# A decoder trunk on eight cores: the order of square roots, tile statistics, first loads and the pool product

### What does this kernel compute?

```python
h = rmsnorm(x, norm_g)
xa, ga, xb, gb, ma, mb = split(h @ w_in)       # widths 1024, 1024, 512, 512, 1024, 1024
xa = conv4(xa)                                 # causal, depthwise
r, i = sigmoid(heads(xa) @ w_a), sigmoid(heads(xa) @ w_x)      # 8 heads of 128
a = exp(-8 * r * softplus(-lam))
u = sqrt(1 - a * a) * (i * xa)
ya = scan(h_t = a_t * h_(t-1) + u_t) * silu(ga)
yb = scale * (grouped(window_mean(xb) - xb) @ w_pool) * silu(gb)  # windows 2, 4, 8, 16
m = sigmoid(ma) * (ya @ P_lru) + sigmoid(mb) * (yb @ P_pool)
x = x + m @ w_out
x = x + sigmoid(rmsnorm(x) @ w_pg) * (p @ w_pe)
y = rmsnorm(x)                                 # x: 16 x 2048 x 1024, f32
```

### What was edited?

On ScalarE the two square roots of an odd step come first in the step, ahead of the copy of the product xa, and the copy (xb) or tanh (gb) of the pool product comes ahead of the tanh of the gate products r and i. On TensorE, and in the order of the banks, the pool product moves from behind ma and mb to in front of r and i. The four row squares of tile 1 are taken two each in steps 1 and 2 (before: one each in steps 0 to 3), its statistics at step 3 (before 4), spread at step 4 (before 5), and its eight normalisations in steps 4 to 6 (before 5 to 7). The queue that loads the rows of x for this, and all that it loads behind them, waits until the first pool weights have landed; those weights, and all behind them on GpSimd's queue, wait for the sixth of the eight chunks of tile 0.

```diff
-    return 0 if t == 1 else 8 * (t - 1) - 2
-SQUARES = {stats_step(t) + h: 4 * t + h for t in range(1, NT) for h in range(4)}
-RSTD = {stats_step(t) + 4: t for t in range(1, NT)}
-SPREAD = {stats_step(t) + 5: t for t in range(1, NT)}
-NORMS = {5: [(1, i) for i in range(4)], 6: [(1, 4), (1, 5)], 7: [(1, 6), (1, 7)]}
+    return 8 * (t - 1) - 2
+SQUARES = {1: [4, 5], 2: [6, 7]}
+SQUARES.update({stats_step(t) + h: [4 * t + h] for t in range(2, NT) for h in range(4)})
+RSTD = {3: 1}
+RSTD.update({stats_step(t) + 4: t for t in range(2, NT)})
+SPREAD = {4: 1}
+SPREAD.update({stats_step(t) + 5: t for t in range(2, NT)})
+NORMS = {4: [(1, 0), (1, 1)], 5: [(1, i) for i in (2, 3, 4)], 6: [(1, i) for i in (5, 6, 7)]}
...
 # ring1: order of the banks; the TensorE block moves its products in the same way
             names.append(("ga", q - GLAG))
+        if q < NQ:
+            names.append(("xb", q // 2) if q % 2 == 0 else ("gb", q // 2))
         if 0 <= q - RLAG < NQ:
             names += [("r", q - RLAG), ("i", q - RLAG)]
         if 0 <= n < NQ:
             names += [("ma", n), ("mb", n)]
-        if q < NQ:
-            names.append(("xb", q // 2) if q % 2 == 0 else ("gb", q // 2))
...
 # SyncE's queue, behind the chunks of tile 0
+                e.wait_ge(d_xb[0], 16)
                 for i in range(4, 8):
                     load_xin(i)
...
 # GpSimd's queue
                 load_f(XA, d_xa[0])
+                e.wait_ge(d_xT0[5], 16)
                 load_f(XB, d_xb[0])
...
 # ScalarE, one step
+                    if q % 2 == 1 and q >= 3 and q <= NQ + 1:
+                        for i in (q - 3, q - 2):
+                            e.wait_ge(p_cl, i + 1)
+                            e.activation(out=be[i % 3], in_=be[i % 3], func=AF.Sqrt, scale=-1.0, bias=1.0).then_inc(a_sq, 1)
                     if q in SPREAD:
                         spread(SPREAD[q])
...
-                    if q % 2 == 1 and q >= 3 and q <= NQ + 1:
-                        for i in (q - 3, q - 2):
-                            e.wait_ge(p_cl, i + 1)
-                            e.activation(out=be[i % 3], in_=be[i % 3], func=AF.Sqrt, scale=-1.0, bias=1.0).then_inc(a_sq, 1)
                     if 0 <= p < NQ:
                         bank = filled1(e, "ga", p)
...
+                    if q < NQ and q % 2 == 0:
+                        bank = filled1(e, "xb", g)
...
+                    if q < NQ and q % 2 == 1:
+                        bank = filled1(e, "gb", g)
...
                     if 0 <= r < NQ:
                         sr = r % 8
                         bank = filled1(e, "r", r)
```

More of the change, by code:

```diff
@@ L363, in _ @@
                         store_wp(n + 2)
-                    if q in SQUARES and 8 <= SQUARES[q] < 4 * NT - 1:
-                        load_xin(SQUARES[q] + 1)
+                    for i in SQUARES.get(q, ()):
+                        if 8 <= i < 4 * NT - 1:
+                            load_xin(i + 1)
                     if j >= 1 and j + 1 < NT:
@@ L605, in _ @@
                         project("ga", p, w_f[:, GA + p % 8], hT[p // 8 % 3], 8)
+                    if q < NQ and q % 2 == 0:
+                        if q in (0, 4):
+                            e.wait_ge(d_xb[q // 4], 16)
+                        project("xb", g, w_f[:, XB + g % 4], hT[j % 3], 8)
+                    if q < NQ and q % 2 == 1:
+                        if q in (1, 5):
+                            e.wait_ge(d_gb[q // 4], 16)
+                        project("gb", g, w_f[:, GB + g % 4], hT[j % 3], 8)
                     if 0 <= r < NQ:
@@ L618, in _ @@
                         project("mb", n, w_m[:, 8 + n % 8], hT[n // 8 % 3], 8)
[L619 to L626, removed]
                     if q % 2 == 0 and 0 <= g - 1 < NQ // 2:
@@ L752, in _ @@
                         e.activation(out=thg[:], in_=bank[:], func=AF.Tanh, scale=0.5).then_inc(a_tg, 1)
+                    if q < NQ and q % 2 == 0:
+                        bank = filled1(e, "xb", g)
+                        if g >= 1:
+                            e.wait_ge(v_df, g)
+                            e.wait_ge(p_hb, g)
+                        e.activation(out=xbs[:, 15:T + 15], in_=bank[:], func=AF.Copy).then_inc(a_xb, 1)
+                    if q < NQ and q % 2 == 1:
+                        bank = filled1(e, "gb", g)
+                        if g >= 1:
+                            e.wait_ge(v_yb, g)
+                        e.activation(out=sgb[:], in_=bank[:], func=AF.Tanh, scale=0.5).then_inc(a_sg, 1)
                     if 0 <= r < NQ:
@@ L770, in _ @@
                         e.activation(out=be[r % 3], in_=ba[r % 3], func=AF.Square).then_inc(a_e2, 1)
-                    if q in SQUARES:
-                        square(SQUARES[q])
+                    for i in SQUARES.get(q, ()):
+                        square(i)
                     if 0 <= n < NQ:
@@ L779, in _ @@
                         e.activation(out=thb[:], in_=bank[:], func=AF.Tanh, scale=0.5).then_inc(a_tm, 1)
[L780 to L790, removed]
                     if q < NQ:
```

### What does the profiler show before the change?

The page is one execution under the profiler, slowest core; times in us unless marked ns, Lnnn a source line. Parts: engine busy times, 40 slices in busy tenths (PEclk is TensorE's granted clock), DMA queues, the critical chain, the costliest instruction groups (busy, mean ns, idle before and its releaser), DMA issues.

```text
span 1130.5 us, 19290 instructions; the slowest of 8 cores (1115.3 to 1130.5 us)
## 1 busy us (share of the span) xinstructions
PE 1046.6 (93%) x4954; PEld 479.9 (42%) x4954; DVE 831.4 (74%) x1171; ACT 715.2 (63%) x1133; POOL 403.3 (36%) x642
## 2 busy tenths in 40 slices
PE   0865799998999999999999999999989999999994
PEld 0332344443444444444444444444434444444442
DVE  2578789876778987787886888678325777777775
ACT  2776877866777776787777777666113555455553
POOL 6254535432443342425344342342002333333331
PEclk9986999999999999999999999999999999999998
DMA  9997434546427341331232211111753555555542
GB/s 203 210 168 137 117 94 112 145 57 149 135 71 102 123 132 57 94 112 57 88 113 78 79 38 57 39 45 55 241 190 90 161 165 167 173 158 175 178 138 78
DMA packets 70332, 135.12 MB, mean 120 GB/s; under 512 B 6080, under 2 KB 34880, under 8 KB 69824
## 3 DMA queue, kind: packets, MB, share of 16 engines
q1 hardware_dynamic: 58256, 112.74, 31.4%
q0 software_dynamic: 11824, 21.11, 13.3%
q10 hardware_dynamic: 144, 0.04, 0.0%
HBM read 126.65 MB, written 33.03 MB: 141 GB/s over the span
## 4 chain that ended last, share of the span: by engine, by line
PE 66%; DVE 9%; issue 7%; DMA 7%; ACT 5%; POOL 3%; SPq 1%; DVEq 0%; ACTq 0%; POOLq 0%
PE ps L575 54%; PE qs L657 4%; DMA xT<-xT 4%; PE qs L671 4%; DVE xr L984 2%; DVE th L993 2%; ACT junk L825 2%; PE ps L612 2%; DMA thg<-xT 2%; DMA w_p<-scr_wp 1%; DVE xr L996 1%; POOL stat L440 1%; POOL stat L443 1%; PE qs L678 1%; SPq L339 1%
## 5 line engine op out<-in xcount | busy, mean ns | idle before, releaser
L575 PE MATMUL ps<-hT,w_f_sb 128*128 128x512 bf16 x1536 | 366.8, 389 | 12.3 <-DVE hT L843 11.8
L575 PEld LDWEIGHTS ps<-hT,w_f_sb 128*128 128x128 bf16 x1536 | 153.6, 100 | 205.0 <-issue 34.4
L575 PE MATMUL ps<-hT,w_m_sb 128*128 128x512 bf16 x1024 | 233.0, 380 | 4.8 <-DVE sgb L907 4.8
L882 DVE SCALAR_TENSOR_TENSOR bx<-xs,cst,bx 128x512 f32<-128x512 f32 x192 | 157.6, 821 | 10.5 <-ACT bx L742 9.7
L575 PEld LDWEIGHTS ps<-hT,w_m_sb 128*128 128x128 bf16 x1024 | 100.3, 98 | 126.6 <-issue 6.7
L527 POOL TENSOR_SCALAR be<-be 128x512 f32<-128x512 f32 x64 | 66.9, 1045 | 244.2 <-ACT be L770 237.0
L575 PE MATMUL ps<-ya,w_p 128*128 128x512 bf16 x512 | 122.4, 382 | 3.2 <-DMA w_p<-scr_wp 3.2
L671 PE MATMUL qs<-w_pg_sb,x1nT 128*128 128x512 bf16 x512 | 120.9, 379 | 2.6 <-ACT x1nT L813 2.6
L918 DVE SCALAR_TENSOR_TENSOR bx<-bx,be 128x512 f32<-128x512 f32 x64 | 44.8, 700 | 103.3 <-ACT be L747 103.3
L657 PE MATMUL qs<-w_out_sb,mI 128*128 128x512 bf16 x512 | 115.6, 379 | 1.9 <-DVE thb L891 1.4
L738 ACT ACTIVATE xs<-ps 128x512 f32<-128x512 f32 x64 | 38.2, 597 | 114.5 <-PE ps L575 114.5
(11 more groups left out here) (108 smaller groups left out, 1683.3 us busy)
## 6 DMA issues: line engine op xcount, KB each, us to landing
w_p<-scr_wp SPq DMA_DIRECT2D x56, 384.0 KB, 3.4
xr<-x SPq DMA_DIRECT2D x32, 512.0 KB, 4.4
y<-xr SPq DMA_DIRECT2D x32, 512.0 KB, 2.6
xT<-xT SPq DMA_DIRECT2D x56, 256.0 KB, 5.5
xin<-x SPq DMA_DIRECT2D x24, 512.0 KB, 4.1
m_scr<-mT SPq DMA_DIRECT2D x64, 128.0 KB, 1.7
mI<-m_scr SPq DMA_DIRECT2D x16, 512.0 KB, 5.4
w_f_sb<-w_in POOLq DMA_DIRECT2D x12, 512.0 KB, 43.9
```

Of the source, the lines that this page charges most:

```text
L575: ins = e.matmul(bank[:], lhsT=w[:, k, :], rhs=src[:, k, :], start=(k == 0), stop=(k == nk - 1))
L882: e.scalar_tensor_tensor(out=bx[q % 4], in0=xs[:, tap:tap + T], scalar=col(CW + tap * 8 + s), in1=bx[q % 4], op0=ALU.mult, op1=ALU.add).th ...
```

### How fast was the old version?

| | us |
|---|---|
| time, median of 3 runs (1129.1 to 1131.08) | 1130.34 |
| the profiled execution: time | 1132.09 |
| the profiled execution: span of the slowest core | 1130.5 |
| spans of the 8 cores | 1115.3 to 1130.5 |
| TensorE busy | 1046.6 (93%) |
| VectorE busy | 831.4 (74%) |
| ScalarE busy | 715.2 (63%) |
| GpSimd busy | 403.3 (36%) |

### What was predicted before the run?

Waits of TensorE were taken to bound the opening, TensorE's own work the rest of the first phase from about 140 us. 1130 - 13 (opening) + 3 (bank order) gives 1120 us, range 1106 to 1138.

### Did it help?

New time over old: 1.0122, so slower.

The changed kernel took 1147.51 us (median of 4 runs, 1138.72 to 1150.1) beside 1130.71 us for the kernel before on the same chip: a ratio of 1.0122, 95% interval 1.009 to 1.0153. It is slower, by about 14 us.

The account below looks back on a forecast made before the run.

Parts of the forecast that it names:

- The step that failed: Steady stretch, even steps: with roots first, sgb ends at about 582.2 to 582.7, before the bank is wanted at 582.98; 3 us charged.
- TensorE never idles from about 140 us on: First phase from about 140 us to its end: TensorE always busy, so nothing can be won there.
- The strongest way to the other side: Some 26 even steps: VectorE stays late, each stalls TensorE 1.9 us, +49 us, about 1166 us; chance of slower 0.28.
- 13 us off: Opening: sum of 3 us (first product), 6 us (pool product before the gates) and 4 us (tile 1's normalised input).
- the first product: Start of the opening: x rows no longer crowd the first weights, pool weights wait for x; 3 us sooner, an estimate.
- the wait for tile 1's normalised input: Opening: the input comes one step sooner; 4 us of the 8.7 us wait counted as won.
- the 6 us for the pool product in front of the gates: Opening: pool product fills TensorE's wait for the convolution; at most 5 x 1.7 us, of which 6 us counted.

### Why was the prediction wrong?

The forecast was 1120 us and faster; the kernel took 1147.51 us against 1130.71, a ratio of 1.0122 (1.009 to 1.0153).

**The main cause.** The change lists the pool product earlier in the order in which the eight PSUM banks are handed out. (A step of the first phase handles one block of 128 channels and takes some 11.7 us; a regular step is one behind the opening in which no input comes late.) By that, the gate product ga of every even step takes the bank that held the pool gate product gb of the step before. VectorE empties that bank with an operation called sgb here, and the gate product asks for it eight matmuls into the step. TensorE waited 21.1 us in 18 waits for that operation on the slowest core. With the banks alone put back in the old order, and every engine's instructions left in the changed order, 0.9 us of the wait was left and the time was 0.9884 (0.9841 to 0.9926) of the kernel before: the order of banks costs 1.0122 - 0.9884 = 0.0238, about 27 us of 1130.71 (some 19 to 35 by the ends of the two intervals). The kernel before with this order of banks and nothing else took 1.0447 (1.0406 to 1.0488) of its time.

**The step that failed.** The prediction saw this bank, saw that sgb ended 1.9 us too late in the pair of steps it looked at, and then wrote the lateness off: the 2.63 us for which VectorE waited for the square roots would go, so that it "just fits", with 3 us charged for all pairs. The wait for the roots did go, from 103.3 us to 7.8 over the whole span. But sgb did not come earlier by as much. In step 46, the worst of its tile, 3.15 us of waiting went and sgb came 1.05 us earlier against TensorE's step, 1.5 us after the bank was wanted. In the kernel before, part of GpSimd's window sums ran while VectorE stood waiting for the roots (in the step before, the wait ended at 551.44 us, and two sums had started at 549.38 and 550.58); without that wait the sums fall beside VectorE's convolution and scan, whose means rose from 821 to 912 ns and from 1413 to 1563 ns. With the sums cut to 15 columns the means were 743 and 1276 ns and no wait for sgb was left in the regular steps. So freed time was taken to be gained time, though another engine had been using it. A margin of 0.3 to 0.8 us, read from one pair, was then priced as if it held in all. Where 3 us were charged, the order of banks cost 15.1 us in the regular steps, on every core, and about 10 more on the slowest core, as follows.

**A second part of the same step.** The prediction counted regular steps only, and said that TensorE never idles from about 140 us on. It does in the kernel before too: there TensorE waited 4.8 us in two steps, around 275 and 373 us, in which VectorE had waited for a late chunk of x. In the changed kernel, when such a chunk came 3.9 us late, TensorE stood 5.2 us; in the old order of banks a chunk 3.6 us late cost TensorE 2.3.

**The strongest way to the other side** was rightly named: the bank asked for 1.9 us early in some 26 steps, 49 us. With the new order of banks and the roots still late, TensorE's wait for sgb was 50.4 us in 24 waits and the time rose by 0.0447 x 1130.71 = 50.5 us. Roots first took away more than half of it, not nearly all.

**The opening was mis-sized too.** This is the stretch up to about 140 us, in which TensorE still waits for the first two tiles. Expected were 13 us off. At the pool's weight product, near the end of step 8, the changed kernel was 13.6 us ahead (101.9 against 115.5), but at the same product of step 12, where the waits of the opening are over, 7.3 us were left (149.2 against 156.5). With the banks put back in the old order the changed kernel had the same 7.3 us there. Its whole time was then 0.0116 x 1130.71 = 13.1 us below that of the kernel before, and that this equals the 13 us expected is luck: on the slowest core 4.3 us were won after step 12, in the steps with a late chunk, where the prediction saw nothing to win. Of the terms, the first product was put 3 us sooner and came 4.7 us sooner (23.6 against 28.3); the wait for tile 1's normalised input, put 4 us shorter, fell from 11.8 to 3.1 us. But the 6 us for the pool product in front of the gates were not there: with the pool product back in its old place entirely the ratio was 0.9885 (0.9842 to 0.9928), the same as with it in front and the old banks. The wait it fills came back as other waits of the opening. How the gain divides among roots first, the earlier statistics and the held loads was not tried.

### What carries over to other kernels?

When work is moved on an engine that writes to a ring of buffers, the list of buffers need not move with it: for every entry read who empties the buffer eight places earlier, and by when, and keep the order with the most slack. In this kernel the moved product went with the old list, and that was about 27 us better than with the new one. A wait that is taken away is only worth its length if no other engine worked in it; look at what ran during the wait before it is booked as gain.

### What did the runs show of the hardware?

VectorE and GpSimd lengthen each other. Beside window sums the convolution operation took 1.55 and 1.47 us and the scan 2.07, against 0.74 and 1.27 us alone; the second and third sums went from means of 1070 and 1499 ns before to 1322 and 1784 ns after, when more of them ran beside VectorE. Not all of GpSimd's work grew: its clipping of the squares fell from a mean of 1045 to 767 ns. The Trainium skill, on the page "SBUF — State Buffer", section "SBUF: two separate sides", says that a VectorE operation with two inputs in SBUF and a GpSimd operation that reads SBUF contend for a shared port pair, and that whichever starts first holds it for the whole instruction while the other blocks. The trace agrees as far as it goes: the convolution and the scan, which read two such inputs, gained 0.7 to 0.8 us each beside sums of 1.1 to 1.8 us; the rows show the longer times, not who held the port.

After a long wait TensorE itself ran slower for a while. In steps 22 and 30 of the changed kernel, after waits of 5.20 and 5.15 us, the next 16 matmuls took 4.95 and 6.50 us, against 3.61 us in step 46 after a wait of 1.51. The granted clock of TensorE was 0.73, between its two levels, from 269 to 274 us and 0.54, near the lower one, from 371.6 to 378 us; it was back at 1.00 in the 6 us that followed each.
